# Two changes at once in a two-block transformer kernel: the smallest expert group unsplit in 64 slots, and compression chunks placed among query and value chunks

## The chip, the core and the metric

The kernel runs on one core of a Trainium2 chip. The metric is the device time of one launch in microseconds; less is better.

## What is computed

`reference()` runs two model blocks over 256 tokens (272 with 16 meta tokens in the first block) of width 1024, in float32, with batch 1. The change touches the second block, whose second layer has the attention of `mixer_c` and both of whose layers end in `hier_moe`. Cut to what matters:

```
def mixer_c(x, w_in, ...):
    p = x @ w_in                                # queries 1024, six key/value sets of 256, gates 24
    k_cmp = gelu(blocks(kv[0][0]) @ w1[0]) @ w2[0]   # 15 blocks of 32 tokens x 128, 4096 -> 256 -> 128
    v_cmp = gelu(blocks(kv[0][1]) @ w1[1]) @ w2[1]
    # three softmax attentions (compressed, selected, window), summed by sigmoid gates
    return out @ w_out

def hier_moe(x, ...):
    g_idx = top_k(x @ wr_g, 1)                  # one of 4 groups for each token
    e_w = softmax(top_k(e_logits of that group, 2)) * g_w
    h = silu(x @ w_gate[e]) * (x @ w_up[e])     # 16 experts, 4 in each group, hidden 512
    return sum over e of (h * gate[e]) @ w_down[e]
```

A token's two experts lie in one group, so each group of four experts works on the tokens that chose it. The smallest of the four groups can't have more than 64 of the 256 tokens.

## The kernel before

All weights pass once, as a stream of chunks of 128 x 1024 float32 (512 KB), loaded by the queue of SyncE in the order in which TensorE calls `chunk()`. A chunk lands in a **place** of a ring: four places (`ring`, `RING` = 4), and for the expert stages six (`ROUTED_RING`, line 56; the two more lie in `SQ`). `Splits.place` (line 275) gives each chunk its place; SyncE waits until the chunk that had the place is done with, and starts the load.

Most products are **split**: a float32 matrix is taken as a high and a low part in a format that TensorE takes in one pass. ScalarE copies the chunk to `W_HI` (line 1332), VectorE writes the rest to `W_LO` (line 1831; GpSimd does it in some stages of the first block), and `mm` (called at line 581) gives three matmuls: high x high, low x high, high x low. A split chunk leaves its place as soon as both parts are made, up to `SPLIT` = 4 chunks ahead of TensorE. An **unsplit** product is one float32 matmul, which the profile shows as two records; its chunk leaves its place when TensorE is through.

`SCHEDULE` is a list of steps. Each engine walks it and runs the function of that name that it has; on ScalarE and VectorE, `Follower` makes the split of later chunks at marks in between (`limit`, line 289; `abreast`, lines 1683 and 2460, in the expert stages). PSUM's eight banks are given out by `Banks`; a matmul that starts a bank waits until its last reader is done.

**Expert stage** (`moe_lead` and `experts_order`, line 2694, for each of two layers, 192 chunks). VectorE's `order` (line 2342) counts tokens in the groups, puts the largest first, writes the places of the groups' weights in the stream to `ORD` and makes the selection matrix `DM` (tokens x 3 groups x 128 slots). SyncE reads `ORD` when it comes to a group's first chunk (line 2686). The largest group runs on all 256 tokens: `wide` and `wide_down` take 24 matmuls of 256 columns for a chunk. The other three run on 128 slots each: `gather` multiplies the tokens by `DM` (into `XG_HI`, `XG_LO`), `rows` takes 6 matmuls of 512 columns for a gate or up chunk, `rows_turn` transposes the hidden rows by four matmuls, `rows_down` takes 6 matmuls for a down chunk, and `scatter` adds the rows to the totals. Experts 4 to 15 go in order; between their chunks stand `wide` chunks (for experts 4 to 11) and `wide_down` chunks (for 12 to 15). All these products are split.

**Layer 1's projections and compression** (`c_in`, line 1211, then `compress`, line 1226). First 4 chunks of compression sources, 8 of queries, 4 of keys, 4 of values, all split but the first; then two times 8 chunks of `c_cmp_w1`, unsplit, four matmuls each of 32 stationary and 256 moving columns into the four 32-row strips of one bank. Between them stand the score windows of heads 0 to 2 (`c_windows`), the small products of compression and the transposes of probabilities.

## Time and profile before

| | |
|---|---|
| median of 3 runs | 2201.56 us (2201.32 to 2208.43) |
| the profiled execution | 2208.29 us, span 2206.5 us |
| mean granted clock of TensorE | 0.964 of full speed |
| TensorE matmul / VectorE / ScalarE / GpSimd busy | 94% / 69% / 54% / 15% of the span |
| read from HBM | 394 MB, 179 GB/s over the span |

The profile is of one execution. A share of busy time is a mean over stages with different limits, so what bounds a stage is read from that stage: from the chain of waits, which follows from the last instruction back to whatever released it, and from tables of stretches. "Granted clock" is the share of full speed that the chip allowed TensorE. Matmuls are pipelined, so a record is longer than the distance to the next one; the price of one is that distance.

### The profile page before, as it was taken

The numbers are of one execution on the slowest core, as the hardware profiler recorded it, in microseconds if no ns is written. First come the engines' busy times: TensorE is split into PE (matmuls) and PEld (weight loads), VectorE is DVE, ScalarE is ACT, GpSimd is POOL, SyncE is SP. The second block draws the span as 40 slices with busy tenths as digits, with TensorE's granted clock in tenths as the row PEclk, the third lists the DMA queues.
The fourth block names the chain that finished last, engine by engine and source line by source line (L and its number), as shares of the span: only waits on it lengthen the run. The fifth ranks groups of instructions, "written<-read, shape, count | busy, mean of one in ns | idle before, by whom it ended". The sixth has DMA issues, their size and how long they took to land.

```text
span 2206.5 us, 37165 instructions
## 1 busy us (share of the span) xinstructions
PE 2064.5 (94%) x13966; PEld 1816.4 (82%) x13966; DVE 1515.7 (69%) x2359; ACT 1197.9 (54%) x1668; POOL 325.4 (15%) x203
## 2 busy tenths in 40 slices
PE   7999899999998899999997799999989879999997
PEld 6997678999998668999765798888877569888886
DVE  6994557565997467765356768888764457888876
ACT  3575625343565754444343467676654546666765
POOL 4753201010763300110000010000000001000000
PEclk9999999999998899999998899999999799999999
DMA  4543134554543314565322268899835325898883
GB/s 170 176 134 113 63 114 157 176 184 135 182 163 116 105 49 161 183 201 182 134 98 84 106 206 294 303 312 313 283 131 164 114 71 185 299 311 304 306 291 132
DMA packets 110099, 397.44 MB, mean 180 GB/s; under 512 B 12121, under 2 KB 14305, under 8 KB 109793
## 3 DMA queue, kind: packets, MB, share of 16 engines
q1 hardware_dynamic: 108864, 394.01, 53.0%
q8 instruction: 111, 1.82, 0.3%
q10 hardware_dynamic: 1056, 1.06, 0.2%
q14 instruction: 68, 0.55, 0.1%
HBM read 393.96 MB, written 1.06 MB: 179 GB/s over the span
## 4 chain that ended last, share of the span: by engine, by line
PE 65%; DVE 23%; ACT 6%; DMA 3%; issue 3%; SPq 0%; DVEq 0%; ACTq 0%
PE psum L581 64%; DVE psum L1843 5%; DVE W_LO L1831 3%; DMA ring<-in_weights 3%; DVE region L1836 3%; ACT W_HI L1332 1%; DVE region L1839 1%; ACT region L1341 1%; PE psum L589 1%; ACT SQ L1337 1%; ACT region L1337 1%; DVE RS L1868 1%; DVE region L1843 1%; DVE SQ L1836 1%; DVE HN L1843 1%
## 5 line engine op out<-in xcount | busy, mean ns | idle before, releaser
L1332 ACT ACTIVATE W_HI<-ring 128x1024 fp32r<-128x1024 f32 x535 | 568.6, 1063 | 371.0 <-PE psum L581 249.0
L1831 DVE TENSOR_TENSOR W_LO<-ring,W_HI 128x1024 fp32r<-128x1024 f32 x435 | 538.1, 1237 | 225.4 <-ACT W_HI L1332 213.0
L2610 POOL TENSOR_TENSOR W_LO<-ring,W_HI 128x1024 fp32r<-128x1024 f32 x100 | 247.0, 2470 | 253.7 <-ACT W_HI L1332 252.4
L581 PE MATMUL psum<-HN_HI,W_HI 128*128 128x272 f32 (+1 forms) x800 | 239.2, 299 | 0.7 <-POOL W_LO L2610 0.4
L581 PE MATMUL psum<-X_HI,W_HI 128*128 128x256 f32 x808 | 231.7, 287 | 8.7 <-DVE W_LO L1831 6.3
L581 PE MATMUL psum<-HN_HI,W_LO 128*128 128x272 f32 (+1 forms) x800 | 233.9, 292 | 0.0
L581 PE MATMUL psum<-X_LO,W_HI 128*128 128x256 f32 x808 | 227.1, 281 | 0.0
L581 PE MATMUL psum<-X_HI,W_LO 128*128 128x256 f32 x808 | 227.0, 281 | 0.0
L581 PE MATMUL psum<-HN_LO,W_HI 128*128 128x272 f32 (+1 forms) x700 | 204.6, 292 | 0.0
L1341 ACT ACTIVATE region<-psum 128x272 f32<-128x272 f32 (+13 forms) x205 | 83.2, 406 | 186.1 <-PE psum L581 177.8
L1831 DVE TENSOR_TENSOR W_LO<-SQ,W_HI 128x1024 fp32r<-128x1024 f32 x128 | 157.1, 1228 | 38.5 <-ACT W_HI L1332 34.1
L1332 ACT ACTIVATE W_HI<-SQ 128x1024 fp32r<-128x1024 f32 x128 | 136.1, 1063 | 68.0 <-PE psum L581 65.7
L581 PE MATMUL psum<-FN_HI,W_HI 128*128 128x272 f32 (+1 forms) x592 | 169.3, 286 | 1.5 <-DVE FN_LO L1836 0.7
L581 PEld LDWEIGHTS psum<-X_HI,W_HI 128*128 128x128 f32 x808 | 154.5, 191 | 15.5 <-issue 11.1
L581 PE MATMUL psum<-FN_LO,W_HI 128*128 128x272 f32 (+1 forms) x592 | 166.7, 282 | 0.0
L581 PE MATMUL psum<-FN_HI,W_LO 128*128 128x272 f32 (+1 forms) x592 | 166.6, 281 | 0.0
L581 PE MATMUL psum<-W_HI,XG_HI 128*128 128x512 f32 x384 | 152.9, 398 | 11.5 <-DVE W_LO L1831 9.5
L581 PEld LDWEIGHTS psum<-HN_HI,W_HI 128*128 128x128 f32 x800 | 155.5, 194 | 7.7 <-issue 5.7
L2620 POOL TENSOR_TENSOR SGM<-SGM,GB 128x512 f32<-128x512 f32 x16 | 22.5, 1407 | 930.5 <-ACT GB L1341 635.8
L581 PEld LDWEIGHTS psum<-X_LO,W_HI 128*128 128x128 f32 x808 | 154.7, 191 | 1.6
L581 PEld LDWEIGHTS psum<-HN_HI,W_LO 128*128 128x128 f32 x800 | 155.7, 195 | 0.0
L581 PEld LDWEIGHTS psum<-X_HI,W_LO 128*128 128x128 f32 x808 | 155.1, 192 | 0.0
(351 smaller groups left out, 4808.1 us busy)
## 6 DMA issues: line engine op xcount, KB each, us to landing
ring<-in_weights SPq DMA_DIRECT2D x616, 512.0 KB, 4.3
SQ<-in_weights SPq DMA_DIRECT2D x128, 512.0 KB, 4.9
XT<-in_x SPq DMA_DIRECT2D x1, 1088.0 KB, 5.1
SQ<-bias_by_distance ACTq DMA_DIRECT2D x1, 1024.0 KB, 9.7
out<-XT SPq DMA_DIRECT2D x8, 128.0 KB, 1.9
CST<-in_consts SPq DMA_DIRECT2D x1, 923.5 KB, 6.9
PAR<-in_params SPq DMA_DIRECT2D x1, 572.0 KB, 7.9
GATE<-in_consts SPq DMA_DIRECT2D x1, 192.0 KB, 6.9
```

The costliest lines, as they stand in the source:

```text
L581: ins = nc.tensor.matmul(dst, w, x, start=start, stop=stop, skip_group_check=True)
L589: ins = nc.tensor.transpose(dst, src, ident(k))
L1332: lane(nc.scalar.activation(W_HI[:, s % SPLIT, :], ring_slot(n), ACT.Copy), split_hi)
L1337: lane(nc.scalar.activation(dst, src, f, **kw), sem_)
L1341: nc.scalar.activation(dst, src, f, **kw).then_inc(banks.freed(key), 1)
L1831: lane(nc.vector.tensor_tensor(W_LO[:, s % SPLIT, :], ring_slot(n), W_HI[:, s % SPLIT, :].bitcast(F32), ALU.subtract), split_lo)
L1836: lane(nc.vector.tensor_tensor(dst, a, b, op), done)
L1839: ins = nc.vector.tensor_scalar(dst, a, s1, s2, op0) if op1 is None else nc.vector.tensor_scalar(dst, a, s1, s2, op0, op1)
L1843: lane(nc.vector.scalar_tensor_tensor(dst, a, s, b, op0, op1), done)
L1868: lane(nc.vector.reciprocal(ap, ap))
L2610: lane(nc.gpsimd.tensor_tensor(W_LO[:, s % SPLIT, :], ring_slot(n), W_HI[:, s % SPLIT, :].bitcast(F32), ALU.subtract), split_pool)
L2620: lane(nc.gpsimd.tensor_tensor(x, x, GB[:, e : e + 1, :].to_broadcast([128, 2, 256]), ALU.mult), sem("weighted_gate"))
```

## The change

Expert stages. Among the three smaller groups the smallest goes last. It has 64 slots. Its products are unsplit: `XG_WHOLE` holds its gathered tokens whole. A gate chunk and an up chunk are taken as a pair (`rows_pair`), gate into the lower 64 rows of a bank and up into the upper 64, in turn; a down chunk (`halves_down`) puts its two column halves in the two row halves of one bank. The gathered columns are still 384 wide (the last 64 repeat). VectorE's `order` ends with the largest and the smallest group; GpSimd orders the rest, writes `ORD` for groups 1 to 3 and makes `DM`. The first gather stands two chunks later, and two chunks have two gathers each. The ring of the expert stages has eight places, two of them in `BIAS_A`.

Layer 1. Each query chunk is followed by a chunk of `c_cmp_w1[0]`, each value chunk by one of `c_cmp_w1[1]`; keys come before queries. Windows 0 to 2 stand among the queries. The ring there still has four places.

```diff
-ROUTED_RING = 6
+ROUTED_RING = 8
...
+    for j in range(8):
+        out += [q[j : j + 1], w1[0][j : j + 1]]
+    for c in range(4):
+        out += [v[c : c + 1], w1[1][c : c + 1]] + ([w2] if c == 1 else [])
+    out += [w1[1][4:], w2, feature_chunks(i["c_w_out_2"][0]), moe(1)]
...
+            def rows_pair(l, e, c):
+
+                key = ("moe", l, "pair", e)
+                dst, done = again(*key) if c else take(*key, bank=2 * (e % 2))
+                gate, up = (expert_chunk(l, part, e, c, split=False) for part in ("gate", "up"))
+                gate_release = state["release"].pop()
+                for k in range(2):
+                    x, first = XG_WHOLE[:, 2 * c + k, :], c + k == 0
+                    mm(dst[HALF[0], :], x, gate[:, 512 * k : 512 * k + 512], first, (c, k) == (3, 1))
+                    if k == 0:
+                        mm(dst[HALF[1], :], x, up[:, :512], first, False)
+                state["release"].append(gate_release)
+                for j in range(2):
+                    last = (c, j) == (3, 1)
+                    mm(dst[HALF[1], 256 * j : 256 * j + 256], x, up[:, 512 + 256 * j : 768 + 256 * j], False, c == 3, done if last else None)
...
+            def halves_down(l, e, c):
+
+                first, last = e % GROUP + c == 0, e % GROUP == GROUP - 1 and c == 3
+                dst, done = take("moe", l, "rows", 2, 0, bank=1) if first else again("moe", l, "rows", 2, 0)
+                w = expert_chunk(l, "down", e, c, split=False)
+                if c == 0:
+                    banks.await_read(pe, ("moe", l, "turned", e))
+                for j in range(2):
+                    mm(dst[HALF[j], :], HS_WHOLE[:, c, :], w[:, 512 * j : 512 * j + 512], first, last, done if last and j else None)
...
+                if s == 2:
+                    banks.await_read(pe, ("moe", l, "rows", 2, 0))
+                    for m in range(4):
+                        for p, tile in enumerate((XG_HI, XG_LO)):
+                            for j in range(2):
+                                dst, done = total(l, 2 * j + m // 2)
+                                mm(dst[:, 256 * (m % 2) : 256 * (m % 2) + 256], slot_rows(tile, 2)[HALF[j], m, :], DT[HALF[j], 2, :], False, p == 1,
+                                   done if p == 1 and m % 2 else None)
+                    return
...
+            def rows_pair(l, e, c):
+                if c == 3:
+                    abreast(l, "rows_pair", e, c)
+                    fn(SGB[HALF[1], :], wait_bank("moe", l, "pair", e)[HALF[0], :], ACT.Silu, sem("slot_gate"))
...
+                tt(MS[:, 64:68], MS[:, 20:24], MS[:, 24:28], ALU.subtract)
+                lane(nc.vector.tensor_reduce(MS[:, 64:65], MS[:, 24:28], AX.X, ALU.add))
+                lane(nc.vector.tensor_copy(ORD[:, 0:1], MS[:, 64:65]), sem("order"))
                 ln_scale(2 * l, range(6, KT))
+                sizes = MT[:, 0:3]
+                tt(sizes, bc(MS[:, 0:1], [128, 3]), MS[:, 1:4], ALU.subtract)
+                tt(sizes, sizes, largest[:, 1:4], ALU.mult)
+                tt(sizes, sizes, MS[:, 1:4], ALU.add)
+                stt(sizes, sizes, 4.0, cst("rank", 0, 3), ALU.mult, ALU.subtract)
+                lane(nc.vector.tensor_reduce(MT[:, 3:4], sizes, AX.X, ALU.min))
+                tt(MT[:, 4:7], sizes, bc(MT[:, 3:4], [128, 3]), ALU.is_equal, sem("smallest"))
...
+                    tt(XG_WHOLE[:, k, :], src[:, 256:320], XG_HI[:, k, 256:320].bitcast(F32), ALU.add)
+                    free(nc.vector.tensor_copy(XG_LO[:, k, :256], src[:, :256]), "gathered", l, 1, k)
...
+            def order(l):
+
+                pool.wait_ge(sem("smallest"), l + 1)
+                largest = MS[:, 12:16]
+                lane(nc.gpsimd.tensor_copy(MS[:, 40:44], MS[:, 56:60]))
...
+                lane(nc.gpsimd.tensor_copy(ORD[:, 1:4], MS[:, 65:68]), sem("order_rest"))
+                banks.await_read(pool, ("iota", l))
+                for i in range(2):
+                    for s in range(1, 4):
+                        at, x = DM[:, i, 128 * s - 128 : 128 * s], IOTA[:, :]
+                        if s == 3:
+                            at, x = at.rearrange("p (a b) -> p a b", a=2), IOTA[:, None, :64].to_broadcast([128, 2, 64])
+                        ins = nc.gpsimd.tensor_scalar(at, x, MS[:, 56 + 4 * i + s : 57 + 4 * i + s], MS[:, 48 + 4 * i + s : 49 + 4 * i + s], ALU.is_equal, ALU.mult)
+                        lane(ins, sem("slots_chosen") if (i, s) == (1, 3) else None)
...
+                if g and (l, "rest") not in begin:
+                    begin[l, "rest"] = n
+                    sp.wait_ge(sem("order_rest"), l + 1)
...
+        pair = [("rows_pair", l, e, c) for c in range(4)]
+        if e < 3 * GROUP:
+            s += row("gate", e) + between[:1] + pending[:1] + row("up", e)[:2] + between[1:2] + row("up", e)[2:]
+        else:
+            s += pair[:2] + between[:1] + pending[:1] + pair[2:3] + between[1:2] + pair[3:]
...
-            s += [("split_x", 1), ("c_in",), ("blocks", 0), ("blocks", 1), ("c_windows", 0), ("c_windows", 1)] + press(0, 0, 1, 2)
-            s += [("c_norm_windows", 0), ("c_norm_windows", 1)] + press(0, 3) + [("c_windows", 2)] + press(0, 4, 5, 6, 7) + [("c_norm_windows", 2), ("c_gelu", 0)]
-            s += press(1, 0) + [("c_hidden", 0)] + press(1, 1) + [("c_blocks", 0)] + press(1, 2) + [("c_compressed",)] + press(1, 3)
+            s += [("split_x", 1), ("c_src",), ("blocks", 0), ("c_keys",), ("c_gates",), ("blocks", 1)]
+            beside = {2: [("c_windows", 0)], 3: [("c_windows", 1)], 5: [("c_norm_windows", 0)], 6: [("c_norm_windows", 1)], 7: [("c_windows", 2)]}
+            for j in range(8):
+                s += [("c_query", j)] + beside.get(j, []) + press(0, j)
+            s += [("c_gelu", 0), ("c_value", 0), ("c_norm_windows", 2)] + press(1, 0) + [("c_hidden", 0), ("c_value", 1)] + press(1, 1)
+            s += [("c_blocks", 0), ("c_value", 2)] + press(1, 2) + [("c_compressed",), ("c_value", 3)] + press(1, 3)
```

The table of steps tells little of where instructions come to stand, so three places follow as each engine runs them (line numbers of the changed kernel differ from those of the kernel before; a row with x4 stands for four alike in a run).

TensorE in layer 0, from the turn of expert 12 on, before: four transposes, then expert 13's first gate chunk, split.

```order
L589 MATMUL psum<-CST,HS 128x128 x4
L581 MATMUL psum<-W_HI,XG_HI 128x512
L581 MATMUL psum<-W_LO,XG_HI 128x512
L581 MATMUL psum<-W_HI,XG_LO 128x512
L581 MATMUL psum<-W_HI,XG_HI 128x512
L581 MATMUL psum<-W_LO,XG_HI 128x512
L581 MATMUL psum<-W_HI,XG_LO 128x512
L581 MATMUL psum<-W_HI,XG_HI 128x512
```

The same place with the change (`SQ` and `BIAS_A` hold places of the ring):

```order
L1220 MATMUL psum<-CST,HS 128x64 x4
L605 MATMUL psum<-SQ,XG_WHOLE 64x512 x3
L605 MATMUL psum<-SQ,XG_WHOLE 64x256 x2
L605 MATMUL psum<-BIAS_A,XG_WHOLE 64x512 x3
L605 MATMUL psum<-BIAS_A,XG_WHOLE 64x256 x2
L605 MATMUL psum<-XK_HI,W_HI 128x256
```

Two gate-and-up pairs of expert 13, unsplit on 64 columns, stand behind a turn of half the size, and the first `wide_down` chunk behind them.

TensorE in layer 1, behind the gates, before: windows, then the chunks of `c_cmp_w1[0]` one behind the other, since all queries, keys and values are over.

```order
L581 MATMUL psum<-region 128x256
L581 MATMUL psum<-region 128x512
L581 MATMUL psum<-ring,region 32x256 x16
L581 MATMUL psum<-region 128x256
L581 MATMUL psum<-region 128x512
L581 MATMUL psum<-ring,region 32x256 x16
L581 MATMUL psum<-ring,MIX 32x256 x4
L581 MATMUL psum<-region 128x30 x2
```

With the change, at the third query chunk:

```order
L605 MATMUL psum<-X_LO,W_HI 128x256
L605 MATMUL psum<-X_HI,W_LO 128x256
L605 MATMUL psum<-region 128x256
L605 MATMUL psum<-region 128x512
L605 MATMUL psum<-ring,region 32x256 x4
L605 MATMUL psum<-X_HI,W_HI 128x256
L605 MATMUL psum<-X_LO,W_HI 128x256
```

The window's 256 and 512 columns and one compression chunk (the four of 32 columns) now stand between the split products of the third query chunk and those of the next.

GpSimd around the start of layer 0's expert stage, before: low parts, sums for a norm and a memory clear, then only the products with the spread gates of the small groups.

```order
L2610 TENSOR_TENSOR W_LO<-ring,W_HI 128x1024 x50
L2643 TENSOR_TENSOR F<-F,RS 128x256
L2644 TENSOR_TENSOR F<-F 128x256 x32
L2648 MEMSET region 128x8x3
L2620 TENSOR_TENSOR SGM<-SGM,GB 128x512 x16
```

With the change, behind the memory clear:

```order
L2732 COPY MS<-MS 128x4
L2726 TENSOR_TENSOR MS<-MS 128x4
L2726 TENSOR_TENSOR MS<-MS 128x16 x3
L2726 TENSOR_TENSOR MT<-MS,MT 128x15
L2726 TENSOR_TENSOR MT<-MT 128x5 x2
L2726 TENSOR_TENSOR MT<-MS 128x15
L2726 TENSOR_TENSOR MT<-MT 128x15
L2726 TENSOR_TENSOR MS<-MS,MT 128x5x3
L2750 COPY MS<-MT 128x5
L2751 CAST ORD<-MS 128x3
L2758 TENSOR_SCALAR DM<-IOTA,MS 128x128 x6
L2767 TENSOR_TENSOR SGM<-SGM,GB 128x512 x8
```

Twelve small operations and the six of `DM` came to GpSimd, ahead of its products with the gates, of which eight are left here in place of sixteen.

## Rows read from the trace of the kernel before

**Rows 1.** The page, part 1: busy time, share of the span and instructions of each engine.

```profile
PE 2064.5 (94%) x13966; PEld 1816.4 (82%) x13966; DVE 1515.7 (69%) x2359; ACT 1197.9 (54%) x1668; POOL 325.4 (15%) x203
```

**Rows 2.** The chain of waits, 2055 to 2190 us: start, us, what.

```profile
2061.16 4.38 PE psum L581 x18
...
2184.08 0.70 DVE XT L2498
```

**Rows 3.** Stretches: length, busy us of PE, PEld, DVE, ACT, POOL, granted clock, DMA share, GB/s.

```profile
2061.00:2184.00 123.00, 122.81 (x750) 109.15 (x751) 91.36 (x81) 77.80 (x79) 0.00 (x0) 1.00 0.80 268
2050.00:2100.00 50.00, 48.24 (x270) 40.91 (x269) 42.52 (x41) 33.70 (x35) 0.00 (x0) 1.00 0.90 306
```

**Rows 4.** Stretches of TensorE alone: length, PE busy, granted clock, DMA share, GB/s.

```profile
1690.00:1695.00 5.00, 5.00 (x39) 0.97 0.00 0
1695.00:1700.00 5.00, 5.00 (x31) 0.69 0.00 0
1705.00:1710.00 5.00, 3.24 (x24) 0.50 0.80 270
1715.00:1720.00 5.00, 3.64 (x22) 0.50 0.87 256
```

**Rows 5.** The timeline of TensorE, 2100 to 2110: start, us of one, operation.

```profile
2100.89 0.28 PE L581 MATMUL psum<-XK_HI,W_HI 128*128 128x256 f32 x1
...
2103.64 0.39 PE L581 MATMUL psum<-W_HI,XG_HI 128*128 128x512 f32 x1
...
2106.39 0.39 PE L581 MATMUL psum<-W_HI,HS_HI 128*128 128x512 f32 x1
```

**Rows 6.** The timeline of TensorE, 205 to 226.

```profile
208.41 2.06 PE L581 MATMUL psum<-region,ring 128*64 128x272 f32 x16
210.40 2.95 PE L581 MATMUL psum<-ring,region 128*128 128x512 f32 x6
```

**Rows 7.** Groups of TensorE by form: records, busy us, mean ns.

```profile
L581 PE MATMUL psum<-ring,XT 128*128 128x512 f32 x64 | 27.9, 594 | 0.0
```

**Rows 8.** The page, part 5: the two halves of a split.

```profile
L1332 ACT ACTIVATE W_HI<-ring 128x1024 fp32r<-128x1024 f32 x535 | 568.6, 1063 | 371.0 <-PE psum L581 249.0
L1831 DVE TENSOR_TENSOR W_LO<-ring,W_HI 128x1024 fp32r<-128x1024 f32 x435 | 538.1, 1237 | 225.4 <-ACT W_HI L1332 213.0
```

**Rows 9.** A stretch with free places; columns as in group 3.

```profile
1820.00:1825.00 5.00, 3.36 (x16) 3.39 (x17) 4.72 (x9) 3.70 (x5) 0.00 (x0) 0.50 1.00 389
```

**Rows 10.** Groups of GpSimd by form.

```profile
L2644 POOL TENSOR_TENSOR F<-F 128x256 f32<-128x256 f32 x32 | 25.4, 793 | 106.5 <-ACT F L1341 106.4
...
L2635 POOL TENSOR_SCALAR PAR<-PAR 128x20 f32<-128x20 f32 x16 | 6.7, 421 | 8.2 <-PE psum L581 6.8
```

**Rows 11.** The timeline of VectorE, 1813 to 1820.

```profile
1814.39 0.17 DVE L2357 CAST ORD<-MS 128x4 int32<-128x4 f32 x1
...
1816.94 2.26 DVE L1839 TENSOR_SCALAR DM<-IOTA,MS 128x128 fp32r<-128x128 f32 x6
```

**Rows 12.** The timeline of ScalarE, 1844 to 1848.

```profile
1846.51 0.49 ACT L1341 ACTIVATE XG_HI<-psum 128x384 fp32r<-128x384 f32 x1 [1.44 <-PE psum L581]
```

**Rows 13.** The timeline of TensorE, 1640 to 1745, in parts.

```profile
1640.24 0.38 PE L581 MATMUL psum<-X_HI,W_HI 128*128 128x256 f32 x1
...
1689.87 0.40 PE L581 MATMUL psum<-PAR,CST 1*128 1x24 f32 x2
...
1694.23 4.52 PE L581 MATMUL psum<-region 128*128 128x256 f32 x8
1698.68 1.93 PE L581 MATMUL psum<-ring,region 128*32 128x256 f32 x32
...
1717.82 7.01 PE L581 MATMUL psum<-region 128*128 128x15 f32 x32
...
1731.73 0.64 PE L581 MATMUL psum<-ring,MIX 128*32 128x256 f32 x8 [1.34 <-DMA ring<-in_weights]
```

**Rows 14.** DMA issues, 1700 to 1735: form, count, KB each, median us to landing.

```profile
ring<-in_weights SPq DMA_DIRECT2D x16, 512.0 KB, 4.8
```

186 lines of the change are left out of this document (121 added, 65 removed).

## The prediction

> **What bounds the kernel now.** I read four views: the page for the whole, the chain of waits for where the end is set, the table of stretches for each stage, and the timeline of TensorE for the price of a piece. TensorE is busy 94% of the span [rows 1]. In the last part of each expert stage (experts 12 to 15, the smallest group) the chain is TensorE alone from 2061.16 to 2184.08 us, 122.9 us [rows 2]; there TensorE is busy 122.81 of 123 us at the full clock, while VectorE and ScalarE are at 74% and 63% and the queue brings 268 GB/s [rows 3]. So a matmul taken out of this stretch is worth its full time, and a split taken off VectorE or ScalarE is worth nothing by itself. The other place the change touches, layer 1's projections and the compression behind them, has two halves. Until 1690 us TensorE is full; from 1690 to 1700 the queue carries nothing, since all four places hold compression chunks not yet due; from 1705 to 1720 TensorE is busy 65 to 73% of each 5 us, at the lower clock (0.50 granted, 1.2 GHz), waiting for those chunks one by one [rows 4].
>
> **First part, the smallest group unsplit.** *Prices.* A wide chunk is 24 matmuls of 256 columns, 2.75 us from its first to the next chunk's first; two row chunks of six 512-column matmuls follow in 2.75 us, so 1.37 us for one [rows 5]. Unsplit, a pair (gate and up chunk) is four matmuls' worth of 512 columns on 64 stationary columns, a down chunk two, and the two halves of PSUM's partitions alternate. The kernel already has this form once: eight unsplit matmuls of 272 columns on 64-column halves take 1.99 us from their start to the next operation's [rows 6], 0.249 us each, where one full unsplit matmul of 512 columns takes two records of 0.436 us, 0.872 us [rows 7], which is 0.463 us for 272. So two halves do run at once. Scaled by 512/272, one costs 0.468 us: 1.87 us for a pair, 0.94 us for a down chunk. *Gain for one layer:* 16 pairs x (2.75 - 1.87) = 14.1 us, 16 down chunks x (1.37 - 0.94) = 6.9 us, together 21.0 us. The best end takes half of 0.872 us (nothing for going into and out of the 64-column form): 1.74 and 0.87 us, 24.2 us. The worst end is that the halves don't overlap: 3.49 us a pair, 1.74 us a down chunk, a loss of 17.8 us; that is a rival. I take 21.0, since the row is of the same form, both ways in and out included.
>
> The eight matmuls of [rows 6] include one way in and one way out and still cost 0.18 us over four passes at full speed. The Trainium skill, TensorEngine Tiling (Array Packing), section Key Properties, says that a change of tiling mode drains the array, which speaks against this change, as it enters and leaves the form some 16 times in a layer; with a drain of one matmul's remaining time (0.39 us shown less 0.23 us to the next [rows 5]) each way it would take 5 us off the 24.2, 19.1 in place of 21.0. The trace agrees in kind.
>
> *Scatter of the third group:* still 16 matmuls, now on 64 rows in two halves; 0 to 0.9 us less, I take 0.5. *Turns, the copies behind them:* as many, shorter, beside other matmuls: nothing. *Splits:* 48 fewer on ScalarE (1063 ns) and VectorE (1237 ns) [rows 8] a layer: nothing, as both had room [rows 3]; if TensorE became a quarter faster there they still would, since they lose two thirds of their work.
>
> *The queue.* Before, a place came free when its chunk was split; an unsplit chunk holds its place until TensorE is through with it, which is why the ring has eight places. The 64 chunks of the stretch must come in about 122.9 - 21 = 102 us, 1.6 us each, 330 GB/s. The queue has shown 389 GB/s over 5 us with its places free [rows 9], 1.35 us a chunk. The shortest run of eight chunks holds one wide one: 2.75 + 7 x 0.93 = 9.3 us, against 8 x 1.35 = 10.8; the missing 1.5 us is about one chunk in hand. I charge 1.5 us a layer.
>
> *The lead.* VectorE stops after the index of the largest group; GpSimd makes the rest of the order and the selection matrix. Twelve small operations at 0.421 us and six of 128 columns at no more than 0.793 us [rows 10] are 10 us, beginning about 2 us after the order is out (1814.39 [rows 11]), so done near 1827. The loads of the second group wait for its middle (near 1822), which the queue reaches once the fifth chunk is split, near 1832; the first gather, now two chunks later, stands behind six wide chunks, past 1843. Both are covered by 9 us or more; without that cover each microsecond late would be one of TensorE's. VectorE gives up the 2.26 us of the selection matrix that lie ahead of its first split [rows 11], but that split also waits for ScalarE's half, so I count 0.4 us won. Lost: the gates' turn now stands right behind the gather whose bank it takes, and the spread behind the next one: each waits for a copy of 0.49 us [rows 12] and its signal, the second perhaps for VectorE's too: 1.4 us. Net 1.0 us worse a layer; between -0.4 and +3.
>
> *Sum for a layer:* -21.0 - 0.5 + 1.5 + 1.0 = -19.0; two layers -38 us.
>
> **Second part, compression among queries and values.** From 1640.24 us (start of the third source chunk) to the end of the last compression chunk (1731.73 + 0.64) is 92.1 us [rows 13]. After the change, piece by piece: two source and four key chunks, 6 x 2.75 = 16.5; gates 4.4 (1689.87 to 1694.23 [rows 13]); eight query chunks each with a compression chunk, 8 x (2.75 + 0.48), the 0.48 from 1.93 us for four of them [rows 13], and three windows of 768 unsplit columns, 3 x 1.31: 29.8. Here the ring has four places and a compression chunk keeps its place until used, so a query chunk two steps on can't be ready sooner than landing 4.8 us [rows 14] and the two halves of the split, 2.3 us [rows 8], after it: 7.1 us and signals for two steps that cost TensorE 6.5, so I take 31 for the 29.8. Values: 4 x 3.23, 1 for the small products, 3.5 for the sixteen 15-column products (7.01 us at the lower clock [rows 4, 13]), 1 for the ring: 18.4. The last four compression chunks come behind, the last one's load beginning when the fourth before it is used: 4.8 + 0.5 = 5.3. Sum 75.6 against 92.1: 16.5 us. The gates' 24-column products, behind which the clock fell (0.69 granted from 1695 to 1700 [rows 4]), now stand before the queries; some 5 us of those at 1.2 GHz cost 2.5. I take 14; ends 6 and 18. What is late next is what was late before: the exps and the values' first products, in the same order.
>
> **Sum.** -38 - 14 = -52 us. The profiled execution took 2208.29 us; the median of the runs is 2201.56 us, 0.3% below. The differences are taken as they are: 2201.56 - 52 = 2149.6, forecast **2150 us**.
>
> **Rivals.** *The queue bounds the last group* (0.15): it keeps the pace it has just ahead of this stretch and in its beginning, 306 GB/s from 2050 to 2100 [rows 3], 1.71 us a chunk, and the 64 chunks take 109.6 us in place of 103.4: 6 us a layer, 2161 us. For it: landings of 4.8 us [rows 14] and places held longer; against it the 389 GB/s. With a rate of 389 GB/s shown, the Trainium skill, DMA: Bandwidth & Descriptors, section on where 436 GB/s comes from, still puts a core's share of HBM at about 358 GB/s; an estimate by it is 1.46 us a chunk, 94 us for 64, no bound on the mean; the trace is above it.
>
> *Four places are too few for the second part* (0.12): ScalarE, in order behind arrivals and window exps, splits late, and each compression chunk costs its landing: about 12 of the 14 us are lost, 2162 us. For it: nothing in the schedule gives the compression chunks more places.
>
> *The halves don't run at once* (0.05): here both halves hold the same stationary rows and stream different weights, where in [rows 6] they share the moving side; were they to queue, the first part costs 2 x (17.8 + 1) = 37.6 us and the second gives 14: 2225 us, slower. It turns slower as soon as a pair takes more than about 3.1 us in place of 1.87. Against it: compression chunks in four 32-column strips with different weights and rows take 0.48 us for four matmuls [rows 13], when one alone takes 0.436.
>
> *The change doesn't take* (0.03, order late, or a new wait that cancels both): near 2200.
>
> **Numbers.** The forecast's case has 0.65. Its best end is 2 x (24.2 + 0.9 + 0.4) + 18 = 69 us less, 2133; the worst without the slower rival joins the queue, the lead at +3 and the second part at 6: 2201.56 - 2 x (21 - 7.5 - 3) - 6 = 2175. Range 2133 to 2177. A measurement of this kernel tells 0.3%, 6.6 us. Faster by more 0.93, within 0.02, slower 0.05.
>
> **What would show it.** Right: the last stretch of each expert stage is 102 to 105 us with 64-column records, a pair in 1.8 to 1.9 us; the queue above 310 GB/s there; VectorE below 50%; the stretch 1640 to 1732 shortened to 76 to 80 us without an empty queue, and little of it at 0.50. Wrong: pairs at 3.5 us; waits of TensorE for ring, SQ or BIAS_A in the last group; waits for a W_LO among the queries; a wait for GpSimd's matrix at the first gather.

## The result, and the profile after

The changed kernel takes 2183.52 us (median of 13 runs, 2174.52 to 2198.86), the kernel before beside it 2205.51 us: a ratio of 0.9903, 95% interval 0.988 to 0.9926. That is 22 us less by the medians and 21 us by the ratio, where 52 were forecast, and outside the range. The profiled execution took 2190.39 us, with a span of 2188.6 us.

Where the span of 17.9 us less comes from is read at landmarks of the two traces: the order's copy to `ORD`, the turns of experts 4 and 11, the last scatter, the third source chunk of layer 1, the end of the last compression chunk. (The mark at the third source chunk lies 0.46 us behind its first product, before and after, so the 92.1 us of the prediction are 91.67 us here. The mark at the last scatter is the start of its last product.) In us:

| stretch | before | after | difference | forecast |
|---|---|---|---|---|
| layer 0: order to first turn (lead) | 76.96 | 81.08 | +4.12 | +1.0 |
| first turn to turn of expert 11 | 168.39 | 168.61 | +0.22 | 0 |
| turn of expert 11 to last scatter | 125.49 | 104.56 | -20.93 | -20.0 |
| last scatter to third source chunk | 25.46 | 25.16 | -0.30 | 0 |
| third source chunk to last compression chunk | 91.67 | 107.26 | **+15.59** | -14 |
| from there to layer 1's order | 82.02 | 84.27 | +2.25 | 0 |
| layer 1: lead | 76.86 | 80.62 | +3.76 | +1.0 |
| first turn to turn of expert 11 | 168.14 | 169.07 | +0.93 | 0 |
| turn of expert 11 to last scatter | 125.74 | 103.93 | -21.81 | -20.0 |
| the rest of the span (ahead of layer 0's order, behind the last scatter) | 1265.77 | 1264.04 | -1.73 | 0 |

The page of the changed kernel, part 1, beside [rows 1]:

```profile
PE 2028.8 (93%) x13838; PEld 1745.3 (80%) x13838; DVE 1389.5 (63%) x2259; ACT 1090.7 (50%) x1570; POOL 345.2 (16%) x241
```

The last stretch of an expert stage: the chain of waits of layer 1 (start, us, what), the same place as [rows 2], and the table of stretches with the columns of [rows 3].

```profile
2065.04 24.42 PE psum L605 x152
2089.46 0.39 PE psum L1220 x4
...
2168.29 0.70 DVE XT L2609
```

```profile
2064.00:2168.00 104.00, 103.63 (x695) 72.87 (x695) 31.08 (x30) 28.95 (x34) 0.00 (x0) 1.00 0.84 314
```

TensorE is still full at the full clock, now for 104 us in place of 125; the queue brings 314 GB/s, and VectorE is busy 30% of the time. The price of a piece, from TensorE's timeline (start, us, operation), as [rows 5] had it before:

```profile
2064.97 1.94 PE L605 MATMUL psum<-SQ,XG_WHOLE 128*64 128x512 f32 x10
2066.74 1.90 PE L605 MATMUL psum<-BIAS_A,XG_WHOLE 128*64 128x512 f32 x10
2068.57 0.39 PE L605 MATMUL psum<-HE_HI,W_HI 128*128 128x256 f32 x1
```

```profile
1536.82 2.80 PE L605 MATMUL psum<-ring,HS_WHOLE 128*64 128x512 f32 x12
1539.54 0.46 PE L1220 MATMUL psum<-CST,HS 64*128 64x64 f32 x4
```

A pair takes 1.77 us to the next pair and 1.83 us to a full-size product; three down chunks take 2.72 us, 0.91 each. Where a pair's two chunks lie in different tiles (gate in `ring`, up in `SQ`), its records can be told apart:

```profile
1542.04 0.64 PE L605 MATMUL psum<-ring,XG_WHOLE 128*64 128x512 f32 x1
1542.05 0.64 PE L605 MATMUL psum<-SQ,XG_WHOLE 128*64 128x512 f32 x1
1542.52 0.59 PE L605 MATMUL psum<-ring,XG_WHOLE 128*64 128x512 f32 x1
1542.53 0.59 PE L605 MATMUL psum<-SQ,XG_WHOLE 128*64 128x512 f32 x1
1542.95 0.59 PE L605 MATMUL psum<-ring,XG_WHOLE 128*64 128x512 f32 x1
```

A product is two records. Gate's begin at 1542.04 and 1542.52, and its next product at 1542.95; up's begin 0.01 us behind each. So one product on 64 columns takes about as long as one on 128 (0.91 us here for the first of a pair, 0.872 in [rows 7]), and the two halves run at once.

Layer 1's projections and compression: the waits in TensorE's timeline (the bracket is the idle time before, and what ended it), and stretches of 5 us.

```profile
1675.14 0.55 PE L605 MATMUL psum<-X_HI,W_HI 128*128 128x256 f32 x1 [4.20 <-DVE W_LO L1934]
...
1682.16 0.36 PE L605 MATMUL psum<-X_HI,W_HI 128*128 128x256 f32 x1 [0.98 <-DVE W_LO L1934]
...
1697.83 0.77 PE L605 MATMUL psum<-W_HI,X_HI 128*128 128x512 f32 x1 [10.74 <-issue]
...
1709.93 0.50 PE L605 MATMUL psum<-W_HI,X_HI 128*128 128x512 f32 x1 [2.50 <-DVE W_LO L1934]
...
1729.85 0.64 PE L605 MATMUL psum<-ring,MIX 128*32 128x256 f32 x8 [1.36 <-DMA ring<-in_weights]
```

```profile
1640.00:1645.00 5.00, 5.00 (x36) 4.93 (x35) 1.47 (x3) 2.72 (x4) 0.00 (x0) 0.80 0.22 80
1645.00:1650.00 5.00, 5.00 (x25) 4.99 (x24) 2.10 (x4) 0.19 (x1) 0.00 (x0) 0.51 0.00 0
1675.00:1680.00 5.00, 4.86 (x23) 4.89 (x24) 1.63 (x9) 2.94 (x10) 0.00 (x0) 0.50 0.60 210
1685.00:1690.00 5.00, 2.09 (x14) 0.79 (x13) 0.32 (x1) 1.06 (x1) 0.00 (x0) 1.00 0.33 130
1690.00:1695.00 5.00, 0.00 (x0) 0.00 (x0) 4.49 (x15) 0.38 (x1) 0.00 (x0) 0.58 0.00 0
1695.00:1700.00 5.00, 2.17 (x5) 1.81 (x6) 1.63 (x5) 4.06 (x11) 0.00 (x0) 0.50 0.09 20
1720.00:1725.00 5.00, 5.00 (x19) 3.17 (x17) 2.37 (x8) 1.40 (x3) 0.00 (x0) 0.50 0.60 211
```

The clock falls five times: behind the gates, behind the wait of 4.20 us, in the hole of 10.7 us before the first value chunk, behind the wait of 2.50 us (0.66 granted from 1710 to 1715), and at the 15-column products. What fills the hole, in ScalarE's timeline:

```profile
1688.94 1.06 ACT L1420 ACTIVATE W_HI<-ring 128x1024 fp32r<-128x1024 f32 x1 [6.33 <-DMA ring<-in_weights]
1690.03 0.38 ACT L1429 ACTIVATE region<-psum 128x256 f32<-128x256 f32 x1
1695.03 0.40 ACT L1425 ACTIVATE MIX<-MIX,SM 128x128 f32<-128x128 f32 x1 [4.62 <-DVE SM L1942]
...
1697.35 0.38 ACT L1429 ACTIVATE region<-psum 128x256 f32<-128x256 f32 x1
```

TensorE goes on at 1697.83, 0.10 us behind the end of the last of these, the copy of the first compression bank (`c_gelu`). The first value chunk had long been split. The copy stood behind the high half of the **second** value chunk (which waited 6.33 us for its load) and behind the exps of window 2, which waited 4.62 us for VectorE's maxima; those stood on VectorE behind the second value chunk's low half. The wait of 4.20 us has the same shape with the exps of window 0, and the wait of 0.98 us with those of window 1 (ScalarE, then VectorE):

```profile
1664.31 1.06 ACT L1420 ACTIVATE W_HI<-ring 128x1024 fp32r<-128x1024 f32 x1 [3.63 <-DMA ring<-in_weights]
1668.59 1.28 ACT L1425 ACT_TABLE_LOAD   x1 [3.21 <-DVE SM L1942]
...
1672.61 1.06 ACT L1420 ACTIVATE W_HI<-ring 128x1024 fp32r<-128x1024 f32 x1
```

```profile
1665.47 1.23 DVE L1934 TENSOR_TENSOR W_LO<-ring,W_HI 128x1024 fp32r<-128x1024 f32 x1 [3.88 <-ACT W_HI L1420]
...
1673.77 1.23 DVE L1934 TENSOR_TENSOR W_LO<-ring,W_HI 128x1024 fp32r<-128x1024 f32 x1 [5.26 <-ACT W_HI L1420]
```

In the lead of layer 1, TensorE's waits are these (and a stretch of 3 us behind them, PE alone):

```profile
1839.92 0.39 PE L605 MATMUL psum<-X_HI,W_HI 128*128 128x256 f32 x1 [1.69 <-DVE W_LO L1934]
1846.72 0.38 PE L613 MATMUL psum<-CST,SM 128*4 128x128 f32 x2 [0.38 <-ACT XG_HI L1429]
1850.92 1.96 PE L605 MATMUL psum<-GATT,CST 4*128 4x256 f32 x8 [0.38 <-ACT XG_HI L1429]
```

```profile
1854.00:1857.00 3.00, 3.00 (x19) 0.61 0.00 0
```

Layer 0 has the same waits, the first of 3.15 us.

### The profile page after: what moved, and what is told of

The parts are those of the page before. It is cut to its first block, busy times and chain, and to the rows that moved or that the text cites. A ratio compares the mean times of both kernels' runs of the same rounds, so it can differ in the third digit from the quotient of the medians.

```text
span 2188.6 us, 36570 instructions
## 1 busy us (share of the span) xinstructions
PE 2028.8 (93%) x13838; PEld 1745.3 (80%) x13838; DVE 1389.5 (63%) x2259; ACT 1090.7 (50%) x1570; POOL 345.2 (16%) x241
## 4 chain that ended last, share of the span: by engine, by line
PE 62%; DVE 24%; ACT 7%; issue 4%; DMA 3%; SPq 0%; DVEq 0%; ACTq 0%
PE psum L605 61%; DVE psum L1946 5%; DVE W_LO L1934 4%; DVE region L1939 3%; DMA ring<-in_weights 2%; ACT W_HI L1420 2%; ACT region L1429 1%; DVE region L1942 1%; DMA BIAS_A<-in_weights 1%; ACT SQ L1425 1%; PE psum L613 1%; DVE RS L1971 1%; ACT region L1425 1%; DVE region L1946 1%; DVE SQ L1939 1%
## 5 line engine op out<-in xcount | busy, mean ns | idle before, releaser
L1420 ACT ACTIVATE W_HI<-ring 128x1024 fp32r<-128x1024 f32 x431 | 457.3, 1061 | 390.1 <-PE psum L605 209.8
L1934 DVE TENSOR_TENSOR W_LO<-ring,W_HI 128x1024 fp32r<-128x1024 f32 x331 | 407.8, 1232 | 250.9 <-ACT W_HI L1420 244.2
L1429 ACT ACTIVATE region<-psum 128x272 f32<-128x272 f32 (+11 forms) x205 | 82.9, 404 | 177.7 <-PE psum L605 167.0
L1934 DVE TENSOR_TENSOR W_LO<-BIAS_A,W_HI 128x1024 fp32r<-128x1024 f32 x76 | 94.8, 1247 | 106.3 <-ACT W_HI L1420 104.6
L605 PE MATMUL psum<-F_HI,W_HI 128*128 128x272 f32 (+1 forms) x512 | 145.7, 284 | 0.0
L605 PE MATMUL psum<-F_LO,W_HI 128*128 128x272 f32 (+1 forms) x512 | 144.8, 283 | 0.0
L605 PE MATMUL psum<-F_HI,W_LO 128*128 128x272 f32 (+1 forms) x512 | 144.8, 283 | 0.0
```

What stands on the lines that cost most here:

```text
L605: ins = nc.tensor.matmul(dst, w, x, start=start, stop=stop, skip_group_check=True)
L1420: lane(nc.scalar.activation(W_HI[:, s % SPLIT, :], ring_slot(n), ACT.Copy), split_hi)
L1429: nc.scalar.activation(dst, src, f, **kw).then_inc(banks.freed(key), 1)
L1934: lane(nc.vector.tensor_tensor(W_LO[:, s % SPLIT, :], ring_slot(n), W_HI[:, s % SPLIT, :].bitcast(F32), ALU.subtract), split_lo)
```

## The experiments

"Stretch" below is the time from the third source chunk to the end of the last compression chunk (91.67 us before, 107.26 with the change). Times are medians, of four runs where not said otherwise; ratios are to the kernel before, timed beside each, with 95% intervals.

### Each part alone

The first part alone keeps layer 1's chunks and steps as before; the second alone keeps the expert stages as before (`+`: the order of the change).

```diff
-            s += [("split_x", 1), ("c_in",), ("blocks", 0), ("blocks", 1), ("c_windows", 0), ("c_windows", 1)] + press(0, 0, 1, 2)
...
+            for j in range(8):
+                s += [("c_query", j)] + beside.get(j, []) + press(0, j)
...
```

> First part of the change alone (expert stages), layer 1's projections and compression in the old order. Theory 'the second part lost what it was to gain': the last stretch of each expert stage stays about 104 us, the lead stays about 4 us longer, and the stretch from the third source chunk to the last compression chunk is back at 92 us; time 2166 us, 17 us below the changed kernel. Rival 'the second part gained as forecast and the loss comes from the expert part's other users of the core (ring of eight, GpSimd)': the stretch stays near 107 us and the time is near 2183 us or above.

> Second part of the change alone (compression among queries and values), expert stages as before. Theory 'the second part lost': slower than the kernel before by 15 to 17 us, 2219 to 2222 us, with the same hole of some 10 us before the first value chunk. Rival 'it gained 14 us as forecast': 2190 us.

First part alone: 2173.96 us, ratio 0.9851 (0.9813 to 0.9889), stretch 90.98 us, last stretches of the expert stages 103.99 and 104.49 us. Second part alone: 2219.12 us (9 runs), ratio 1.0047 (1.0027 to 1.0067), stretch 105.94 us with a hole of 9.47 us before the first value chunk. So the two parts are independent, as far as the ratios tell: one gains some 33 us, the other loses about 10, and the loss is in the second part's own stretch (+14.3 us in the trace) and 2.1 us behind it. The second part's median is 14 us above that of the kernel before, its ratio says 10; runs of one kernel lie up to 24 us apart, and the stretches of the trace are the better witness. The first part's interval holds what was forecast for it (2201.56 - 38, a ratio of 0.983).

### Why the stretch is long: order, places

Moving the window of head 2 from behind the eighth query to behind the first value chunk, and its norm one step later:

```diff
-            beside = {2: [("c_windows", 0)], 3: [("c_windows", 1)], 5: [("c_norm_windows", 0)], 6: [("c_norm_windows", 1)], 7: [("c_windows", 2)]}
+            beside = {2: [("c_windows", 0)], 3: [("c_windows", 1)], 5: [("c_norm_windows", 0)], 6: [("c_norm_windows", 1)]}
...
-            s += [("c_gelu", 0), ("c_value", 0), ("c_norm_windows", 2)] + press(1, 0) + [("c_hidden", 0), ("c_value", 1)] + press(1, 1)
-            s += [("c_blocks", 0), ("c_value", 2)] + press(1, 2) + [("c_compressed",), ("c_value", 3)] + press(1, 3)
+            s += [("c_gelu", 0), ("c_value", 0)] + press(1, 0) + [("c_hidden", 0), ("c_windows", 2), ("c_value", 1)] + press(1, 1)
+            s += [("c_blocks", 0), ("c_value", 2), ("c_norm_windows", 2)] + press(1, 2) + [("c_compressed",), ("c_value", 3)] + press(1, 3)
```

> The changed kernel with one step moved: the score window of head 2 stands behind the first value chunk and not ahead of the copy of the compression's first bank, its norm one step later. Theory 'the first value chunk waits for a bank whose copy stands on ScalarE behind the exps of window 2': the hole of 10.7 us before the first value chunk shrinks to under 4 us, stretch 107 to about 98 us, time 8 us below the changed kernel. Rival 'the ring of four places sets the pace, and any order waits for the loads': the hole moves to another place, the stretch stays within 3 us of 107.

Measured: 2179.58 us, ratio 0.988 (0.9845 to 0.9915); stretch 97.76 us. The hole is gone; a wait of 2.94 us stands at a later value chunk, and the one among the queries stays (4.29 us). So the hole came from the copy's place behind the exps.

Two more places for the chunks of this stage, in `BIAS_A`, given to the chunk whose place was used longest ago:

```diff
-        slot = n % RING
+        oldest = lambda slots: min(slots, key=lambda s: self.last.get(s, -1))
+        slot = oldest((*range(RING), 6, 7) if self.more else range(RING))
...
-            slot = m if m >= RING else (len(self.slot) - len(self.routed) + m) % RING
+            slot = m if m >= RING else slot
...
+                splits.more = name in ("c_src", "c_keys", "c_query", "c_value", "compress", "c_blocks")
```

> The changed kernel with six places for the chunks of layer 1's projections and compression (two more in BIAS_A, which nothing else uses there). Theory 'four places': the second value chunk lands earlier, its split no longer holds up ScalarE and VectorE, and both the hole of 10.7 us and the wait of 1.4 to 2.5 us among the values go; stretch about 92 us or less, time 13 to 18 us below the changed kernel. Rival 'ScalarE's order (exps ahead of copies) sets it': the hole only shrinks to 5 to 6 us, time 6 us below.

Measured: 2173.02 us, ratio 0.9845 (0.9812 to 0.9878); stretch 89.97 us. In TensorE's timeline:

```profile
1675.97 0.36 PE L607 MATMUL psum<-X_HI,W_HI 128*128 128x256 f32 x1 [2.87 <-DVE W_LO L1937]
...
1686.89 0.76 PE L607 MATMUL psum<-W_HI,X_HI 128*128 128x512 f32 x1 [6.08 <-issue]
```

Both theories have a share: 17.3 us went, as the first said, but the hole only shrank to 6.08 us, as the rival said. With both edits:

> The changed kernel with six places in layer 1's projections and compression and the window of head 2 moved behind the first value chunk. With six places alone the stretch from the third source chunk to the last compression chunk took 90.0 us, with waits of 2.9 us (sixth query) and 6.1 us (first value). Theory 'the first value chunk waits for the copy behind the exps': the 6.1 us go, stretch 84 us, time 2167 us. Rival 'a moved window only moves the wait': a wait of 3 to 6 us stands at the second value chunk, stretch 88 to 91 us, time as with six places alone (2173 us).

Measured: 2161.79 us, ratio 0.9788 (0.9772 to 0.9805), but stretch 89.18 us, only 0.8 us less: waits of 3.04 us (a query) and 2.21 us (a value) are left, and TensorE's clock was at 0.50 to 0.83 from 1687 to 1702. The rival's stretch came true: the wait of 6.08 us went, 2.21 us came at a value chunk, and the clock took most of the rest (the table below). The median fell by 11 us, far more than the stretch did in the trace; which part of the kernel that came from isn't known, so the median isn't used as a reason.

Do places help the old order too? Six places with the first part alone:

> First part alone (expert stages), old order in layer 1, with six places for the chunks there. Theory 'what the old order lacked was places, not another order': the waits for loads of 9 us in all between the compression chunks shrink to 3 us and with them part of the time at 1.2 GHz, stretch 91.0 to about 84 us, time 2167 us. Rival 'the loads are late by rate, not by place': 2 us or less won.

Measured: 2172.57 us, ratio 0.9842 (0.9825 to 0.9859); stretch 90.02 us in place of 90.98. They don't; only the mixed order needs them.

### The convoy and the small products

On ScalarE, the exps of windows 0 to 2 become a step of their own, one chunk behind the maxima, and the norm of window 2 goes one value chunk further back (on top of the two edits above):

```diff
+            beside = {2: [("c_windows", 0)], 3: [("c_exp", 0), ("c_windows", 1)], 4: [("c_exp", 1)], 5: [("c_norm_windows", 0)], 6: [("c_norm_windows", 1)]}
...
...
-            s += [("c_blocks", 0), ("c_value", 2), ("c_norm_windows", 2)] + press(1, 2) + [("c_compressed",), ("c_value", 3)] + press(1, 3)
+            s += [("c_blocks", 0), ("c_value", 2), ("c_exp", 2)] + press(1, 2) + [("c_compressed",), ("c_value", 3), ("c_norm_windows", 2)] + press(1, 3)
...
             def c_windows(h):
+                if h == 3:
+                    c_exp(h)
+            def c_exp(h):
                 c_exps(h, h + 1, ((0, 1), (0, 2), (1, 1), (1, 2)))
```

> Six places and the moved window of head 2 (stretch 89.2 us), and on ScalarE the exps of windows 0 to 2 stand one split chunk behind the maxima that VectorE makes for them. Theory 'a convoy: ScalarE's exps wait 3.2 us for VectorE, whose maxima wait for a low half, which waits for ScalarE's high half': ScalarE's waits of 3.2 us and TensorE's waits for W_LO of 3.0 and 2.2 us go, stretch 84 us. Rival 'ScalarE and VectorE are simply full there': stretch unchanged within 1.5 us, as they would be busy over 90% between the fourth query and the first value.

Measured: 2159.58 us, ratio 0.9795 (0.9773 to 0.9816); stretch 81.57 us, more than expected. No wait of TensorE is left in it. ScalarE's exps no longer wait for maxima:

```profile
1661.00 1.06 ACT L1423 ACTIVATE W_HI<-ring 128x1024 fp32r<-128x1024 f32 x1 [1.98 <-DMA ring<-in_weights]
1662.08 1.28 ACT L1428 ACT_TABLE_LOAD   x1
1663.38 0.40 ACT L1428 ACTIVATE GATE<-GATE,SM 128x128 f32<-128x128 f32 x1
```

The small products apart (on top of the two edits, without the exps): the gates' 36 records of 24 columns in two halves, the second behind the second query; the sixteen 15-column products in two halves, a value chunk between.

```diff
-            s += [("split_x", 1), ("c_src",), ("blocks", 0), ("c_keys",), ("c_gates",), ("blocks", 1)]
+            s += [("split_x", 1), ("c_src",), ("blocks", 0), ("c_keys",), ("c_gates", 0), ("blocks", 1)]
+            beside = {1: [("c_gates", 1)], 2: [("c_windows", 0)], 3: [("c_windows", 1)], 5: [("c_norm_windows", 0)], 6: [("c_norm_windows", 1)]}
...
-            s += [("c_blocks", 0), ("c_value", 2), ("c_norm_windows", 2)] + press(1, 2) + [("c_compressed",), ("c_value", 3)] + press(1, 3)
+            s += [("c_blocks", 0), ("c_value", 2), ("c_norm_windows", 2)] + press(1, 2) + [("c_compressed_first",), ("c_value", 3), ("c_compressed",)] + press(1, 3)
```

> Six places and the moved window of head 2, and the two rows of small products apart: the gates' 24-column products in two halves with two query chunks between, the sixteen 15-column products in two halves with a value chunk between. Theory 'TensorE falls to 1.2 GHz behind 4 us or more of small products, and full-size products behind pay for it': no stretch at 0.50 between the gates and the fourth query, and less of it among the values; 20 us at 0.50 to 0.7 become under 8, stretch 89.2 to about 82 us. [...]

Measured: 2164.87 us, ratio 0.9823 (0.9799 to 0.9846); stretch 82.98 us in place of 89.18. Around both halves of the gates the clock stays at 1.00 (stretches of PE alone), where it was at 0.80 and 0.51 in the changed kernel:

```profile
1636.00:1641.00 5.00, 5.00 (x45) 1.00 0.47 136
1641.00:1646.00 5.00, 5.00 (x49) 1.00 0.22 80
1646.00:1651.00 5.00, 5.00 (x48) 1.00 0.60 210
```

The good order (all three edits of order) with the four places of the change:

> The changed kernel with the good order in layer 1 (window of head 2 moved, exps one chunk later, small products in halves) but four places as in the change. Theory 'the four places cost a wait for each landing, whatever the order': stretch 88 us or more, waits for W_LO among the queries and values, time 2168 us. Rival 'the order alone was at fault': stretch 77 us, time 2157 us.

Measured: 2164.31 us, ratio 0.9805 (0.9784 to 0.9827); stretch 85.05 us. TensorE waits again, once for a load:

```profile
1689.14 0.50 PE L605 MATMUL psum<-W_HI,X_HI 128*128 128x512 f32 x1 [2.58 <-DVE W_LO L1943]
...
1706.02 0.64 PE L605 MATMUL psum<-ring,MIX 128*32 128x256 f32 x8 [1.50 <-DMA ring<-in_weights]
```

It lies between the two theories. The four corners settle it: stretch in us

| | four places | six places |
|---|---|---|
| order of the change | 107.3 | 90.0 |
| good order | 85.1 | 75.0 |

The order costs 22 or 15 us, the places 17 or 10; both failed, and each covers a part of the other. For comparison, the old order of before has 91.0 and 90.0. Each is from one trace.

What TensorE did in the stretch parts the waits from the clock. Each row is the stretch of one trace; busy us less 75.0, what the same products take at the full clock in the last row, is what the lower clock cost:

| | stretch | idle | busy | busy less 75.0 | granted clock |
|---|---|---|---|---|---|
| the changed kernel | 107.26 | 19.79 | 87.47 | 12.5 | 0.84 |
| window of head 2 moved | 97.76 | 9.95 | 87.81 | 12.8 | 0.86 |
| six places | 89.97 | 9.30 | 80.67 | 5.7 | 0.92 |
| both | 89.18 | 5.26 | 83.92 | 8.9 | 0.90 |
| both, exps later | 81.57 | 0.00 | 81.57 | 6.6 | 0.92 |
| both, small products in halves | 82.98 | 5.05 | 77.93 | 2.9 | 0.96 |
| good order, four places | 85.05 | 6.98 | 78.07 | 3.1 | 0.98 |
| all (below) | 74.95 | 0.00 | 74.95 | 0 | 1.00 |

With the small products in halves the waits are as before, and 6.0 of the 6.2 us won are the clock's. With the moved window on top of six places 4.1 us of waits went, and the clock cost 3.2 more.

### The lead of the expert stages

```diff
                 for c in range(4):
                     wide(l, "gate", 1, c)
+                    if c == 0:
+                        slots_turn(l)
...
+                follow.to(first("gate", 0) + 6)
                 act.wait_ge(sem("top_gap"), l + 1)
...
+                follow.to(first("gate", 0) + 6)
                 expert_weights(l)
```

(`slots_turn` stood before the loop; the two new lines let ScalarE and VectorE split up to the sixth chunk before they go on with the gates.)

> The changed kernel with two edits to the beginning of an expert stage: one more chunk is split ahead of the gates' small operations, and the turns of the selection matrix stand behind one more wide chunk. Theory 'of the 4 us that the lead became longer, 1.7 to 3.2 are the wait for that split, and 1.5 are TensorE at 1.2 GHz behind a long row of small products': from the order to the first turn 77 to 78 us in both layers in place of 80.6 to 81.1, no 0.61 clock there, time 6 us below the changed kernel. Rival 'the length is set by the copies behind the gathers': no more than 1 us a layer.

Measured: 2182.96 us, ratio 0.9891 (0.9875 to 0.9908); leads 79.85 and 79.61 us in place of 81.08 and 80.62. The wait for the split is 0.31 and 1.19 us in place of 3.15 and 1.69; the clock still falls. In this kernel's layer 0 (stretches of PE alone):

```profile
1272.00:1275.00 3.00, 2.99 (x12) 0.77 0.64 246
1275.00:1278.00 3.00, 3.00 (x20) 0.66 0.02 7
```

Half of the theory holds: the wait is shorter by 2.84 and 0.50 us. For the clock the edit did nothing here, and the leads shrank by less than they differ from trace to trace. The lead's size can't be had from single traces anyway: the unchanged lead took 79.3 to 84.3 us in layer 0 and 78.7 to 83.5 us in layer 1 over eleven traces of kernels that share it, 76.9 to 77.3 and 76.9 to 78.5 us in the three traces with the lead of before. By the middle of these, the new lead costs about 4 us in layer 0 (81.1 against 77.0) and 2 us in layer 1 (80.4 against 78.2).

### What makes the last stretch short

A pair with both of gate's products first, then up's three, so that neighbours lie in the same half of the bank's rows (on the first part alone):

```diff
                     mm(dst[HALF[0], :], x, gate[:, 512 * k : 512 * k + 512], first, (c, k) == (3, 1))
-                    if k == 0:
-                        mm(dst[HALF[1], :], x, up[:, :512], first, False)
+                mm(dst[HALF[1], :], XG_WHOLE[:, 2 * c, :], up[:, :512], c == 0, False)
```

> First part alone, with the products of a pair in another order: both of gate's first, then up's three, so that the halves of PSUM's partitions no longer alternate. Theory 'two 64-column products run at once only when neighbours go to different halves': a pair takes 2.6 to 3.5 us in place of 1.77, the last stretch of each stage 118 to 130 us in place of 104. Rival 'they overlap anyway, since the engine looks further ahead': unchanged, 1.8 us and 104 us.

Measured (one run, 2181.47 us): last stretches 104.38 and 104.18 us. A pair that stands alone takes 1.88 us from its start to the next operation (1503.74 to 1505.62), where it takes 1.87 us in the changed kernel.

The theory falls and the rival came true. Started in the order in which the kernel now lists them, at 0.87 us for a product [rows 7] and with only up's first one beside gate's second, the pair would end no sooner than 0.87 + 0.87 + 0.44 + 0.44 = 2.6 us. A pair with gate in `ring` and up in `SQ` shows what happens instead:

```profile
1544.39 0.64 PE L596 MATMUL psum<-ring,XG_WHOLE 128*64 128x512 f32 x1
1544.40 0.64 PE L596 MATMUL psum<-SQ,XG_WHOLE 128*64 128x512 f32 x1
...
1545.30 0.59 PE L596 MATMUL psum<-ring,XG_WHOLE 128*64 128x512 f32 x1
```

Up's first product begins 0.01 us behind gate's first, though gate's second stands ahead of it in the kernel; that one begins at 1545.30, when the first is over. So the halves run at once here too, and the order within a pair doesn't matter. What brings up's product forward, the trace doesn't say.

Six places in place of eight for the expert stages, one number changed:

```diff
-ROUTED_RING = 8
+ROUTED_RING = 6
```

> First part alone with six places in the expert stages in place of eight. Theory 'unsplit chunks hold their places, so that the ring needs eight': TensorE waits for chunks in the last stretch of each stage, 104 becomes 110 us or more. Rival 'the queue runs ahead anyway': within 1 us of 104.

Measured (one run, 2202.16 us): 120.42 and 118.49 us. The chain of layer 0's last stretch goes through a load at least seven times, in this form:

```profile
1515.77 2.73 PE psum L596 x11
1518.52 0.05 SPq L2781
...
1518.67 5.33 DMA ring<-in_weights
...
1524.08 1.06 ACT W_HI L1396
```

The load begins only when a product of TensorE is through with the place, and the chunk, loaded and split, comes late. Without the two more places the first part would lose 15 of its 21 us in each layer.

### All together

First part, six places in layer 1, all edits of order, and the two edits of the lead:

> All edits together: six places, window of head 2 moved, exps one chunk later, small products in halves, and in the beginning of each expert stage the earlier split and the moved turns. If the terms add up: stretch 78 us (89.2 less 5 and less 6), lead 79.7 us; time 2150 us, about 55 us below the kernel before. Rival 'one wait takes the other's place': 2160 us.

Measured (5 runs): **2151.77 us**, ratio 0.9753 (0.9736 to 0.9769), stretch 74.95 us, leads 79.94 and 79.39 us. It beats both kernels. TensorE in the whole stretch, with the columns of [rows 3]:

```profile
1616.00:1692.00 76.00, 75.42 (x615) 62.90 (x615) 38.60 (x83) 39.77 (x74) 0.00 (x0) 1.00 0.64 221
```

And the same second part beside the expert stages of before:

> The kernel before with the second part of the change alone, mended: six places, window of head 2 moved, exps one chunk later, small products in halves; expert stages as before. If the parts are independent: stretch 75 to 76 us in place of 91.7, and 2 us lost behind it, so 14 us below the kernel before, 2190 us, which is what was forecast for the second part. Rival 'the gain needs the other part': over 2198 us.

Measured: 2187.04 us, ratio 0.9901 (0.9881 to 0.9921); stretch 74.98 us, 16.7 below the kernel before. The parts are independent, and the mended second part gives what was forecast for it or more. TensorE is never idle there and has the full clock.

## Why the prediction was wrong

**The first part's sum held.** The pair was put at 1.87 us and takes 1.77 to 1.88; the down chunk at 0.94 and takes 0.91. The last stretch lost 20.9 and 21.8 us against 20.0 forecast (-21.0, -0.5, +1.5). The queue's 1.5 us did not show: 314 GB/s sufficed with eight places, and the rival "the queue bounds the last group" fell; with six places loads came late and cost some 15 us a layer. The reading behind the price holds too: two halves do run at once, a product in each begins within 0.01 us of the other and takes some 0.9 us, and the rival "the halves don't run at once" fell. That the products alternate in the kernel isn't needed for it, as the pair in the other order shows. The Trainium skill, TensorEngine Tiling (Array Packing), section Key Properties, says that a change of mode drains the array; the traces agree, and it is small: 0.06 us between a pair's 1.77 us before another pair and 1.83 before a full-size product, and 0.1 us for a pair alone.

**The lead was mis-sized.** The term "net 1.0 us worse a layer; between -0.4 and +3" measured +4.1 and +3.8. The loads, the selection matrix and the first gather were covered as said: no wait for GpSimd stands there, although the six operations of the matrix took 7.55 us in layer 1, not 4.8, and ended at 1830.1 where 1827 was forecast. The two copies cost 0.76 us, less than the 1.4. Two things were left out. One is a wait of 3.15 and 1.69 us for a low half: with the gathers two chunks later TensorE reaches the sixth chunk sooner, and VectorE has the gates' small operations (about 6 us) ahead of its split. The other is the clock: TensorE was granted 0.61 from 1854 to 1857 (0.50 from 1854.7 to 1858.1, which costs 1.7 us) where it had 1.00 before. In layer 1 these make 1.69 + 0.76 + 1.7 = 4.2 us, less some 0.3 that VectorE's earlier start gave, against 3.8 measured. The clock fell behind the turn, the spread and the selection's turns, which now stand in one row; but moved apart they did not bring it back, so why it falls there is open. By the middle of many traces the term is 4 us in layer 0 and 2 in layer 1.

**The second part failed**, by +15.6 us in place of -14. The 107.3 us are 75.0 of products at the full clock, 19.8 of idle time and 12.5 that the lower clock cost. The sum of products was right: 75.6 us, and with all edits the stretch takes 75.4 (74.95 and the 0.46 ahead of the mark). Part of that is luck. A query with its compression chunk takes 3.50 us (1657.63 to 1661.13) and not 3.23, so the queries with three windows come to 32.1 us where 31 were taken, and what follows them to 22.1 where 23.7 were put. The sign "waits for a W_LO among the queries", which the prediction named, is there. Three steps failed.

1. "I take 31 for the 29.8", the eight queries. They took 42.2 us (1644.88 to 1687.09), 5.2 of them idle and some 5 lost to the clock. The estimate took a place's cycle, landing and two halves of a split, 7.1 us for two steps, and let nothing else stand in it. ScalarE and VectorE each hold a window's exps and maxima between two splits, and each waits for the other in turn: high half, low half, maxima, exps, high half. With two windows in a row TensorE ran out (4.20 and 0.98 us). Shown by the exps one chunk later: 7.6 us less, 5.3 of them waits and the rest clock.
2. "Values: ... 1 for the ring". The hole of 10.7 us is not a wait for a chunk. It is a wait for a bank, given back by a copy on ScalarE, behind a split that had no place to load into, and behind exps that waited for VectorE. The prediction said of the copies and the order on ScalarE that "what is late next is what was late before", and that sentence is where it went wrong. Shown by the moved window: 9.5 us less, all of it idle time. More places alone also took 4.7 us off the hole.
3. The clock. 2.5 us were counted for the gates, and it cost 12.5: the longer waits and both rows of small products each brought a stretch at 1.2 GHz (the waits of 4.20, 10.74 and 2.50 us did, those of 0.98 and 1.36 us did not). (The kernel before lost to it in this stretch as well: 0.85 granted over 91.67 us.) Shown by the halves: 6.2 us less, 6.0 of them with TensorE busy, while the waits stayed.

The rival "four places are too few" named the right resource and had a chance of 0.12, but a price of 12 us; it stopped at "the gain is lost" and never asked how much worse than before it could be. With the order of the change the places cost 17.3 us. The expectation of 2150 us was that of a kernel whose second part works; the one that has it, with the two edits of the lead, takes 2151.8. That the two numbers agree is in part luck: there the mended second part gains more than forecast, and the leads are still longer than forecast.

Open is the 2.25 us behind the stretch. It takes 81.8 to 84.5 us in most traces, in both groups, so it may be the clock's chance; no run was made for it. How far the clock's share of a stretch repeats from run to run is open too, as each kernel has one trace.

## What to carry to other kernels

When chunks that hold their place until used are mixed among chunks that are split, price each engine's whole queue between two splits, not the place's own cycle: a copy that gives back a PSUM bank is as hard a wait as a missing chunk, and it inherits every wait ahead of it on its engine. Let the operation that needs the other engine's answer stand one chunk behind the one that gives it. Add places and mend the order in one experiment each, since each covers a part of the other.

## What the runs showed of the hardware

- An unsplit float32 product of 512 moving columns on 64 stationary ones takes about as long as on 128 (two records, 0.91 us against 0.872 [rows 7]), but one in each half of the bank's rows runs at the same time, so a product costs 0.44 us.
- A product for the other half of the rows begins beside the running one (0.01 us behind its start) even when another product for the first half stands between them in the kernel.
- At or behind a row of small products on TensorE (24 columns, 4.4 us; 15 columns, 4.1 us) the clock fell to 1.2 GHz; with the same products in two halves, full-size ones between, it did not: 1.00 granted from 1636 to 1651 us where it had been 0.80 and 0.51, and 77.9 us busy in the stretch in place of 83.9.
- The same instructions at the start of an expert stage took 79.3 to 84.3 us from one trace to the next. A difference of 2 us there can't be read from one profile.
